# Exchanging which engine makes the first and the second low halves, and single-expert loops on ScalarE, SyncE and GpSimd

## The chip, the cores and the metric

The kernel runs on one core of one Trainium2 chip. The metric is the device time of one execution in microseconds. The profile is of one execution on the same core.

## The reference

One step of a hybrid backbone in float32, for 128 context tokens and 512 latent tokens (640 in all, 5 tiles of 128), width 1024, two layers. Layer 0: a bidirectional gated DeltaNet, then a dense SwiGLU of width 2816. Layer 1: a pooling mixer, then a SwiGLU with 8 experts of width 1408, of which each token takes two. What matters here:

```python
def swiglu(h, w_gu, w_down):
    gate, up = jnp.split(h @ w_gu, 2, axis=-1)
    return (jax.nn.silu(gate) * up) @ w_down

def moe_swiglu(h, router_w, w_gu, w_down):
    probs = jax.nn.softmax((h @ router_w).astype(jnp.float32), axis=-1)
    top_p, top_i = lax.top_k(probs, TOP_K)
    ...
    for e in range(N_EXPERTS):
        y = y + gates[..., e:e + 1] * swiglu(h, w_gu[e], w_down[e])
    return y
```

## The kernel before

Each engine runs one instruction stream written by hand, ordered by semaphores alone. `ffn(l)` exists once on each engine: `ffn(0)` is the dense layer, cut into two "experts" of width 1408 with all 5 tiles each, `ffn(1)` the routed layer with 8 experts. The routed tokens are scattered into tiles by expert, and an expert has `n` tiles, a number read from a table into a register (1, 2, 2, 1, 2, 1, 2 and 3 here, 14 in all); `c` counts the tiles done before it.

**The product.** Matmuls run in the one-pass float32 format (fp32r), and accuracy comes from splitting each operand into a high part (a copy rounded to fp32r) and a low part (the rest). Each product is three matmuls, high x high, high x low, low x high (lines 1109 to 1111).

**The weights.** An expert's weights come in 18 slots `k` (12 for gate and up, 6 for down) of 1 MB, each of two halves `s`, first and second; `m = 2k + s` numbers the 36 halves. SyncE fills a ring of 3 slots (`wring`, line 431), two DMAs a half, once the low part of that half three slots earlier is done. ScalarE copies a half into `whi` (`high`, line 1733, and line 1758 for the halves of the next expert), a ring of 4 halves: `high_after(m)` waits until TensorE has finished half m and then copies half m + 4. Then the low half, `wlo = wring - whi`, is made by VectorE for the first halves (line 2295) and by GpSimd for the second ones (line 1301). It counts up `slot_split[l][s]`, on which TensorE waits to use the half and SyncE to refill it.

**The order on each engine.** The gate and up product of an expert runs in six groups `j` of four halves. ScalarE: `high_after(4j)`, `h_high` of the group before (the transposed hidden values, line 1777), `high_after(4j+1)`, `high_after(4j+2)`, `silus`, `high_after(4j+3)`. VectorE: `h_low` of the group before, `low(2j+2)`, `products` (Silu times up), `low(2j+3)`, where the argument is the slot. Then the down product, 12 halves `m`: at odd m VectorE makes the low half of slot 14 + m//2. In `ffn(0)` VectorE also adds each tile's result to the residual (`add_y`, lines 2251 and 2253), at m = 5 and m = 11, behind that `low`, and TensorE needs these banks for the tiles from the third on of what comes next (its waits on `y_copied`). In `ffn(1)` ScalarE copies results out (`y_out`, lines 1803 and 1805) and, with VectorE, prepares the next expert's tokens, which ScalarE loads in the middle of the gate and up product (`load_tokens`, line 1764, after j = 1).

**The loops.** In `ffn(1)`, TensorE and ScalarE loop over 4 pairs of experts (lines 1187 and 1869), VectorE over 8 experts (line 2391); SyncE and GpSimd have all experts written out one after the other. ScalarE's pair loop opens with a Silu of a few numbers that nobody reads (line 1870), in front of which its table is loaded.

Of the kernel before, what the change touches and what calls it, by code (L numbers as in the profile page):

```python
# [30 lines left out]
T = 5  # L31
# [98 lines left out]
def backbone(nc, A, out_prompt, out_sample, out_state, mod_dram, xs_dram, ys_dram, xpark, combo_dram):  # L130
    with ExitStack() as ctx:
# [198 lines left out]
        slot_split = [[sem(f"slot_split_{half}{l}") for half in ("first", "second")] for l in range(2)]  # L330
# [73 lines left out]
        def _(sp):  # L404
# [177 lines left out]
            def moe_fill(e, k):  # L582

                expert_fill(1, e, k, gu1[e], A["moe_w_down"][0][e], (0, FE))
# [17 lines left out]
            for e in range(1, 8):  # L602
                for k in range(18):
                    moe_fill(e, k)
# [675 lines left out]
        def _(pool):  # L1280
# [11 lines left out]
            def low_halves(l):  # L1292
# [3 lines left out]
                def low(k, e):  # L1296
                    nk = half_rows(k, 1)
                    w = 256 if k in (10, 11) else 512
                    hs = (2 * k + 1) % HALVES
                    pool.wait_ge(S["slot_hi"], hi_count(l, 2 * k + 1, e))  # L1300
                    pool.tensor_tensor(wlo[:, hs, 0:nk, 0:w], wring[:, ring_p.slot(k), 2:2 + nk, 0:w],  # L1301
                                       whi[:, hs, 0:nk, 0:w].bitcast(F32), ALU.subtract).then_inc(slot_split[l][1], 1)
                for e in range(8 if l else 2):
                    for k in range(18):
                        low(k, e)
# [4 lines left out]
            for l in range(2):  # L1310
                pool.sem_inc(slot_split[l][1], RING)
# [170 lines left out]
        def _(act):  # L1482
# [239 lines left out]
            def ffn(l):  # L1722
# [114 lines left out]
                def expert(e, n, c):  # L1837

                    n2 = T
                    for j in range(6):  # L1840
# [7 lines left out]
                        if l and j == 1:  # L1848
                            n2 = next_count(act, e)
                            load_tokens(n2, c + n)  # L1850
# [14 lines left out]
                    return n2  # L1865

                if l:
                    rn, rc = expert_counts(act, n0)
                    with act.Fori(0, 4) as pair:
                        act.activation(ss[:, bass.ds(pair, 1), 0:1], ss[:, bass.ds(pair + 4, 1), 0:1], ACT.Silu)  # L1870
                        for i in range(2):
                            n, c = this_expert(act, rn, rc)
                            n2 = expert(2 * pair + i, n, c)
                            next_expert(act, rn, rc, n, n2)
# [23 lines left out]
        def _(dve):  # L1898
# [6 lines left out]
            for l in range(2):  # L1905
                for n in ("hTl_ready", "xTl_ready"):
                    dve.sem_inc(F[l][n], 1)
                dve.sem_inc(slot_split[l][0], RING)
# [378 lines left out]
            def ffn(l):  # L2287
                f = F[l]
                ring_v = ring_of[l]
                def low(k, e):  # L2290

                    w = 256 if k in (10, 11) else 512
                    hs = 2 * k % HALVES
                    dve.wait_ge(S["slot_hi"], hi_count(l, 2 * k, e))
# [311 lines left out]
```

## Time and profile before

| | |
|---|---|
| time, median of 3 runs (lowest, highest) | 2285.71 us (2283.95, 2286.37) |
| the profiled execution: its own time, its span | 2283.95 us, 2282.1 us |
| mean granted TensorE clock | 0.944 of full |
| busy share of the span: TensorE, VectorE, ScalarE, GpSimd | 89%, 42%, 32%, 34% |
| dense layer `ffn(0)` | from about 870 to 1360 us |
| routed layer `ffn(1)` | from about 1470 to 2230 us |

Engines in the profile: PE is TensorE's matmuls and PEld its weight loads, DVE is VectorE, ACT ScalarE, POOL GpSimd, SP SyncE; a q behind the name is the engine's sequencer. "idle before <- X" names what ended an engine's idle time; "issue" is time in which it waited for nothing that the profile shows. Shares over the whole span mix stages with different limits, so stretches are read by themselves.

### The profile page before, as it was taken

How to read it: one execution, taken by the hardware profiler on the slowest of the kernel's cores; microseconds unless marked ns; L12 is line 12 of the kernel's file. 1: busy time of each engine (PE TensorE's matmuls, PEld its weight loads, DVE VectorE, ACT ScalarE, POOL GpSimd, SP SyncE). 2: the span in 40 equal slices, each digit the busy share in tenths (PEclk: the TensorE clock that was granted, in tenths of full speed). 3: DMA queues.
4: the chain of work that ended last, by engine and by line, in shares of the span. 5: the costliest groups of instructions: out<-in, count | busy, mean ns of one | idle time of the engine just before them, and what ended most of it. 6: DMA issues, size and time to landing. Idle time of an engine off the chain costs nothing. (4 is left out here: it accounts for less than half of the span.)

```text
span 2282.1 us, 38499 instructions
## 1 busy us (share of the span) xinstructions
PE 2029.0 (89%) x14354; PEld 1532.4 (67%) x14355; DVE 958.3 (42%) x1618; ACT 725.9 (32%) x1193; POOL 772.2 (34%) x474
## 2 busy tenths in 40 slices
PE   4998999999998798999999989399999899899990
PEld 2545776777676546878788867367776677677870
DVE  3203665666566355423222247353333433432226
ACT  0112332333233102222122201164445545544331
POOL 0006224422443112212121233275355645543324
PEclk7899999999999899999999998599999999999995
DMA  7113233223321514224322421586658758765344
GB/s 252 56 37 105 79 106 124 80 72 104 124 80 62 198 52 153 93 88 137 99 94 85 162 92 56 185 279 213 188 184 264 245 181 255 247 197 171 106 162 152
DMA packets 257563, 320.58 MB, mean 140 GB/s; under 512 B 25417, under 2 KB 197713, under 8 KB 257323
## 3 DMA queue, kind: packets, MB, share of 16 engines
q1 hardware_dynamic: 242315, 285.01, 39.0%
q10 hardware_dynamic: 10976, 17.49, 2.2%
q0 software_dynamic: 4032, 14.68, 1.8%
q8 instruction: 175, 2.87, 0.5%
q14 instruction: 65, 0.53, 0.1%
HBM read 284.45 MB, written 32.65 MB: 139 GB/s over the span
## 5 line engine op out<-in xcount | busy, mean ns | idle before, releaser
L1301 POOL TENSOR_TENSOR wlo<-wring,whi 128x1024 fp32r<-128x1024 f32 x182 | 461.0, 2536 | 781.7 <-ACT whi L1733 711.6
L1109 PE MATMUL pp<-whi,xTh 128*128 128x512 f32 (+1 forms) x1152 | 449.7, 390 | 37.5 <-issue 11.6
L1733 ACT ACTIVATE whi<-wring 128x1024 fp32r<-128x1024 f32 (+1 forms) x328 | 318.8, 980 | 454.8 <-PE pp L1111 375.2
L1111 PE MATMUL pp<-wlo,xTh 128*128 128x512 f32 (+1 forms) x1152 | 434.0, 377 | 0.0
L1110 PE MATMUL pp<-whi,xTl 128*128 128x512 f32 (+1 forms) x1152 | 433.6, 376 | 0.0
L2295 DVE TENSOR_TENSOR wlo<-wring,whi 128x1024 fp32r<-128x1024 f32 x182 | 227.3, 1249 | 229.4 <-ACT whi L1733 141.9
L1109 PEld LDWEIGHTS pp<-whi,xTh 128*128 128x128 f32 x1152 | 220.4, 191 | 93.3 <-issue 28.7
L1111 PEld LDWEIGHTS pp<-wlo,xTh 128*128 128x128 f32 x1152 | 219.9, 191 | 40.4
L1110 PEld LDWEIGHTS pp<-whi,xTl 128*128 128x128 f32 x1152 | 220.8, 192 | 34.9
L1109 PE MATMUL pp<-whi,hTh 128*128 128x512 f32 x528 | 212.7, 403 | 8.5 <-DVE ybuf L2251 3.9
L728 PE MATMUL pp<-xT,wring 128*128 128x512 f32 x384 | 206.5, 620 | 2.6 <-ACT scratch L1534 2.0
L1111 PE MATMUL pp<-wlo,hTh 128*128 128x512 f32 x528 | 206.6, 391 | 0.0
L1110 PE MATMUL pp<-whi,hTl 128*128 128x512 f32 x528 | 206.4, 391 | 0.0
L2308 DVE TENSOR_TENSOR hTl<-pp,hTh 128x256 f32 (+1 forms) x144 | 57.9, 402 | 272.4 <-ACT hTh L1777 272.4
L2320 DVE TENSOR_TENSOR hbuf<-hbuf,pp 128x256 f32<-128x256 f32 (+1 forms) x144 | 57.3, 399 | 260.8 <-ACT hbuf L1788 260.8
L1343 POOL TENSOR_TENSOR x<-x,cmd 128x320 f32<-128x320 f32 x96 | 83.2, 884 | 185.8 <-DVE x L2017 116.2
L732 PEld LDWEIGHTS pp<-xT,wring 128*128 128x128 f32 x384 | 73.5, 192 | 93.2 <-issue 93.2
L1109 PEld LDWEIGHTS pp<-whi,hTh 128*128 128x128 f32 x528 | 99.6, 189 | 35.0 <-DVE ybuf L2251 5.6
L1111 PEld LDWEIGHTS pp<-wlo,hTh 128*128 128x128 f32 x528 | 99.4, 188 | 21.7
L1110 PEld LDWEIGHTS pp<-whi,hTl 128*128 128x128 f32 x528 | 99.7, 189 | 18.4
L1600 ACT ACTIVATE x<-pp 128x320 f32<-128x320 f32 (+1 forms) x96 | 37.5, 434 | 184.5 <-PE pp L833 184.3
L1777 ACT ACTIVATE hTh<-pp 128x256 f32 (+1 forms) x144 | 52.6, 365 | 135.8 <-PE pp L1082 135.8
(291 smaller groups left out, 2675.0 us busy)
## 6 DMA issues: line engine op xcount, KB each, us to landing
wring<-in_moe_w_gu SPq DMA_DIRECT2D x320, 256.0 KB, 3.8
wring<-in_ada_w SPq DMA_DIRECT2D x80, 512.0 KB, 4.8
wring<-in_moe_w_down SPq DMA_DIRECT2D x160, 256.0 KB, 3.5
wring<-in_ffn_w_gu SPq DMA_DIRECT2D x80, 256.0 KB, 3.1
wring<-in_dn_w_in SPq DMA_DIRECT2D x96, 128.0 KB, 3.4
wring<-in_ffn_w_down SPq DMA_DIRECT2D x40, 256.0 KB, 3.0
expert_in<-zeros SPq DMA_DIRECT2D x36, 256.0 KB, 3.3
wring<-in_ada_w SPq DMA_DIRECT2D x32, 256.0 KB, 5.2
```

Source lines behind the costliest of these rows:

```text
L728: mm = pe.matmul(bank(b0), w[:, k, :], xT[:, k, 0:512], start=(k == 0), stop=(k == KD - 1))
L732: mm = pe.matmul(bank(b1)[:, 0:P], w[:, k, :], xT[:, k, 512:NT], start=(k == 0), stop=(k == KD - 1))
L1109: pe.matmul(out, hi[:, c0 + c, tt], wh, start=(first and c == 0), stop=False)
L1110: pe.matmul(out, lo[:, c0 + c, tt], wh, start=False, stop=False)
L1111: mm = pe.matmul(out, hi[:, c0 + c, tt], wl, start=False, stop=(last and c == nk - 1))
L1301: pool.tensor_tensor(wlo[:, hs, 0:nk, 0:w], wring[:, ring_p.slot(k), 2:2 + nk, 0:w], whi[:, hs, 0:nk, 0:w].bitcast(F32), ALU.subtract).the ...
L1343: pool.tensor_tensor(per_block(offd[:, d, :]), per_block(adiag[:, d, :]), diag_bc(LEVEL + lv, d), ALU.mult)\
L1733: act.activation(whi[:, hs, 0:nk, 0:w], wring[:, ring_v.slot(k), 2 * s:2 * s + nk, 0:w], ACT.Copy)\
L1777: act.activation(hTh[:, 2 * j:2 * j + nk, bass.ds(t * P, P)], bank(7)[:, 0:nk * P].rearrange("p (k t) -> p k t", k=nk), ACT.Copy)\
L2295: dve.tensor_tensor(wlo[:, hs, :, 0:w], wring[:, ring_v.slot(k), 0:2, 0:w], whi[:, hs, :, 0:w].bitcast(F32), ALU.subtract).then_inc(slot_s ...
L2308: dve.tensor_tensor(hTl[:, 2 * j:2 * j + nk, bass.ds(t * P, P)], bank(7)[:, 0:nk * P].rearrange("p (k t) -> p k t", k=nk), hTh[:, 2 * j:2 ...
L2320: dve.tensor_tensor(hbuf[:, t, 0:w], hbuf[:, t, 0:w], bank(b)[:, w:2 * w], ALU.mult)\
```

## The change

- The low parts change hands: GpSimd makes those of the first halves (`2k`), VectorE those of the second halves (`2k + 1`). VectorE's `low` now takes the number of the half, and its calls stand where they stood, so each waits for the copy of the half behind the one before.
- ScalarE's loop runs over 8 single experts, without the Silu that nobody reads; `load_tokens` moves from the middle of an expert to its beginning.
- SyncE's fills of experts 1 to 7 and GpSimd's low halves become loops, with addresses and semaphore counts worked out in registers.

```diff
--- before.py
+++ after.py
@@ -327,7 +327,7 @@
                                           "down_ps", "half_done", "y_copied", "y_out", "xs_in", "xsT_ps",
                                           "xTh_ready", "xTl_ready") if l or n not in ("xs_in", "y_out")} for l in range(2)]
 
-        slot_split = [[sem(f"slot_split_{half}{l}") for half in ("first", "second")] for l in range(2)]
+        slot_split = [[sem(f"slot_split_{who}{l}") for who in ("pool", "dve")] for l in range(2)]
         yg_in = [sem(f"yg_in{t}") for t in range(T)]
 
         def cmat(m, n=0):
@@ -581,7 +581,9 @@
 
             def moe_fill(e, k):
 
-                expert_fill(1, e, k, gu1[e], A["moe_w_down"][0][e], (0, FE))
+                expert_fill(1, e, k, gu1[e] if isinstance(e, int) else gu1[bass.ds(e, 1)].rearrange("a k n -> (a k) n"),
+                            A["moe_w_down"][0][e] if isinstance(e, int) else
+                            A["moe_w_down"][0][bass.ds(e, 1)].rearrange("a f d -> (a f) d"), (0, FE))
 
             for split in slot_split[0]:
                 sp.wait_ge(split, 36 + RING)
@@ -599,7 +601,7 @@
                 sp.dma_start(xpark[t * P:(t + 1) * P, :], x[:, t, :]).then_inc(S["x_parked"], 16)
             for k in range(3, 18):
                 moe_fill(0, k)
-            for e in range(1, 8):
+            with sp.Fori(1, 8) as e:
                 for k in range(18):
                     moe_fill(e, k)
             ring.base += 144
@@ -1294,13 +1296,12 @@
                 ring_p = ring_of[l]
 
                 def low(k, e):
-                    nk = half_rows(k, 1)
                     w = 256 if k in (10, 11) else 512
-                    hs = (2 * k + 1) % HALVES
-                    pool.wait_ge(S["slot_hi"], hi_count(l, 2 * k + 1, e))
-                    pool.tensor_tensor(wlo[:, hs, 0:nk, 0:w], wring[:, ring_p.slot(k), 2:2 + nk, 0:w],
-                                       whi[:, hs, 0:nk, 0:w].bitcast(F32), ALU.subtract).then_inc(slot_split[l][1], 1)
-                for e in range(8 if l else 2):
+                    hs = 2 * k % HALVES
+                    pool.wait_ge(S["slot_hi"], hi_count(l, 2 * k, e))
+                    pool.tensor_tensor(wlo[:, hs, :, 0:w], wring[:, ring_p.slot(k), 0:2, 0:w],
+                                       whi[:, hs, :, 0:w].bitcast(F32), ALU.subtract).then_inc(slot_split[l][0], 1)
+                with pool.Fori(0, 8 if l else 2) as e:
                     for k in range(18):
                         low(k, e)
                 if l:
@@ -1308,7 +1309,7 @@
                         low(k, 8)
 
             for l in range(2):
-                pool.sem_inc(slot_split[l][1], RING)
+                pool.sem_inc(slot_split[l][0], RING)
             pool.wait_ge(S["pool_const"], 2)
 
             def gate_masks(h):
@@ -1836,7 +1837,9 @@
 
                 def expert(e, n, c):
 
-                    n2 = T
+                    if l:
+                        n2 = next_count(act, e)
+                        load_tokens(n2, c + n)
                     for j in range(6):
                         high_after(4 * j, e, c, n)
                         if j:
@@ -1845,9 +1848,6 @@
                         high_after(4 * j + 2, e, c, n)
                         silus(c * 6 + n * j, n, j)
                         high_after(4 * j + 3, e, c, n)
-                        if l and j == 1:
-                            n2 = next_count(act, e)
-                            load_tokens(n2, c + n)
                     for m in range(12):
                         high_after(24 + m, e, c, n)
                         if m == 0:
@@ -1862,16 +1862,14 @@
                                 xs_high(c + n, t2, g, 7)
                         if m in (5, 11):
                             y_out(c, n, m // 6)
-                    return n2
+                    return n2 if l else None
 
                 if l:
                     rn, rc = expert_counts(act, n0)
-                    with act.Fori(0, 4) as pair:
-                        act.activation(ss[:, bass.ds(pair, 1), 0:1], ss[:, bass.ds(pair + 4, 1), 0:1], ACT.Silu)
-                        for i in range(2):
-                            n, c = this_expert(act, rn, rc)
-                            n2 = expert(2 * pair + i, n, c)
-                            next_expert(act, rn, rc, n, n2)
+                    with act.Fori(0, 8) as e:
+                        n, c = this_expert(act, rn, rc)
+                        n2 = expert(e, n, c)
+                        next_expert(act, rn, rc, n, n2)
                 else:
                     for e in range(2):
                         expert(e, T, T * e)
@@ -1905,7 +1903,7 @@
             for l in range(2):
                 for n in ("hTl_ready", "xTl_ready"):
                     dve.sem_inc(F[l][n], 1)
-                dve.sem_inc(slot_split[l][0], RING)
+                dve.sem_inc(slot_split[l][1], RING)
 
             def add_mod(b, out):
 
@@ -2287,13 +2285,15 @@
             def ffn(l):
                 f = F[l]
                 ring_v = ring_of[l]
-                def low(k, e):
-
+                def low(m, e):
+
+                    k = m // 2
+                    nk = half_rows(k, 1)
                     w = 256 if k in (10, 11) else 512
-                    hs = 2 * k % HALVES
-                    dve.wait_ge(S["slot_hi"], hi_count(l, 2 * k, e))
-                    dve.tensor_tensor(wlo[:, hs, :, 0:w], wring[:, ring_v.slot(k), 0:2, 0:w],
-                                      whi[:, hs, :, 0:w].bitcast(F32), ALU.subtract).then_inc(slot_split[l][0], 1)
+                    hs = m % HALVES
+                    dve.wait_ge(S["slot_hi"], hi_count(l, m, e))
+                    dve.tensor_tensor(wlo[:, hs, 0:nk, 0:w], wring[:, ring_v.slot(k), 2:2 + nk, 0:w],
+                                      whi[:, hs, 0:nk, 0:w].bitcast(F32), ALU.subtract).then_inc(slot_split[l][1], 1)
 
                 def xs_low(i, t, g, b):
                     dve.wait_ge(f["xTh_ready"], 2 * (i + t) + (g + 2))
@@ -2337,11 +2337,11 @@
                             for g in range(2):
                                 xs_low(0, t - 2, g, 6 + g)
                         if t == 3:
-                            low(0, 0)
-                    low(1, 0)
+                            low(1, 0)
+                    low(3, 0)
                 else:
                     for k in range(2):
-                        low(k, 0)
+                        low(2 * k + 1, 0)
                     n0 = dve.value_load(tbl[0:1, 0, 0:1], min_val=1, max_val=T)
                     for g in range(2):
                         xs_low(0, 0, g, 6 + g)
@@ -2356,9 +2356,9 @@
                     for j in range(6):
                         if j:
                             h_low(c * 6 + n * (j - 1), n, j - 1)
-                        low(2 * j + 2, e)
+                        low(4 * j + 5, e)
                         products(c * 6 + n * j, n, j)
-                        low(2 * j + 3, e)
+                        low(4 * j + 7, e)
                         if l and j == 1:
                             n2 = next_count(dve, e)
                         if l == 0 and e == 0 and j < 3:
@@ -2368,7 +2368,7 @@
                             mid_rows()
                     for m in range(12):
                         if m % 2 and (l or e == 0 or m < 8):
-                            low(14 + m // 2, e)
+                            low(28 + m, e)
                         if m == 0:
                             h_low(c * 6 + n * 5, n, 5)
                         if l == 0 and (m == 5 or m == 11 and e == 0):
```

## Rows read from the trace of the kernel before

**Rows 1.** page of the whole execution, its first part
```profile
PE 2029.0 (89%) x14354; PEld 1532.4 (67%) x14355; DVE 958.3 (42%) x1618; ACT 725.9 (32%) x1193; POOL 772.2 (34%) x474
```

**Rows 2.** three experts; us, then busy us per engine, granted clock, DMA share, GB/s
```profile
1478.90:1539.40 60.50, 54.99 (x234) 40.80 (x235) 29.75 (x33) 40.08 (x53) 41.66 (x17) 0.96 0.80 259
...
1539.40:1639.40 100.00, 97.97 (x462) 79.15 (x460) 36.33 (x48) 48.92 (x69) 48.61 (x19) 1.00 0.67 210
...
1740.00:1803.00 63.00, 53.58 (x234) 39.62 (x232) 30.14 (x34) 40.42 (x55) 44.60 (x18) 0.97 0.88 285
```

**Rows 3.** waits of TensorE in the three one-tile experts; total, times, longest
```profile
PE pp L1109 <- POOL wlo L1301: 3.2, 8, 0.6
...
PE pp L1109 <- POOL wlo L1301: 5.3, 7, 2.5
...
PE pp L1109 <- POOL wlo L1301: 4.5, 6, 2.1
```

**Rows 4.** instructions of lines 1301 and 2295 over the routed experts
```profile
L1301 POOL TENSOR_TENSOR wlo<-wring,whi x144: 1294/2668/3392, 1485.6 to 2225.8; 128x1024 fp32r<-128x1024 f32 x112, 128x512 fp32r<-128x512 f32 x32
...
L2295 DVE TENSOR_TENSOR wlo<-wring,whi x144: 679/1225/2727, 1483.1 to 2223.7; 128x1024 fp32r<-128x1024 f32 x128, 128x512 fp32r<-128x512 f32 x16
```

**Rows 5.** timeline in the dense layer; start, duration, idle before in brackets
```profile
1072.76 0.68 DVE L2251 TENSOR_TENSOR ybuf<-pp,ybuf 128x512 f32<-128x512 f32 x1
...
1073.93 1.06 ACT L1733 ACTIVATE whi<-wring 128x1024 fp32r<-128x1024 f32 x1 [2.34 <-PE pp L1111]
...
1076.54 0.50 PE L1109 MATMUL pp<-whi,hTh 128*128 128x512 f32 x1
...
1079.35 0.50 PE L1109 MATMUL pp<-whi,hTh 128*128 128x512 f32 x1 [1.15 <-DVE ybuf L2251]
...
1112.01 0.68 DVE L2251 TENSOR_TENSOR ybuf<-pp,ybuf 128x512 f32<-128x512 f32 x1
...
1120.08 0.79 PE L1109 MATMUL pp<-whi,xTh 128*128 128x512 f32 x1 [4.23 <-DVE ybuf L2251]
...
1324.36 0.79 PE L1109 MATMUL pp<-whi,hTh 128*128 128x512 f32 x1 [2.75 <-DVE ybuf L2251]
```

**Rows 6.** stretch around TensorE's wait at 1120
```profile
1119.00:1126.00 7.00, 5.92 (x14) 4.66 (x15) 1.61 (x3) 0.00 (x0) 0.00 (x0) 0.51 0.33 115
```

**Rows 7.** line 1869 of ScalarE's loop, from 1642 to 1650
```profile
L1869 ACTq COMPARE_BRANCH  x1: 45/45/45, 1642.9 to 1642.9; - x1
...
L1869 ACTq FUSED_REGOPS  x1: 83/83/83, 1646.9 to 1646.9; - x1
```

**Rows 8.** timeline of ScalarE behind that jump
```profile
1649.19 1.28 ACT L1870 ACT_TABLE_LOAD   x1 [7.39 <-issue]
```

**Rows 9.** line 2391 of VectorE's loop, from 1639 to 1640
```profile
L2391 DVEq COMPARE_BRANCH  x1: 56/56/56, 1639.0 to 1639.0; - x1
...
L2391 DVEq FUSED_REGOPS  x1: 170/170/170, 1639.4 to 1639.4; - x1
```

**Rows 10.** DMA queues of one pair's time, 1643 to 1806; packets, MB, share
```profile
q14 instruction: 9, 0.07, 0.2%
```

**Rows 11.** timeline of ScalarE, token load of the first expert
```profile
1495.60 1.45 ACTq L1764 DMA_DIRECT2D x<-expert_in  x2
```

**Rows 12.** timeline of ScalarE, first weight copy of experts 2, 4 and 6
```profile
1543.81 1.06 ACT L1733 ACTIVATE whi<-wring 128x1024 fp32r<-128x1024 f32 x1 [1.44 <-PE pp L1111]
...
1743.43 2.95 ACT L1733 ACTIVATE whi<-wring 128x1024 fp32r<-128x1024 f32 x3 [1.30 <-PE pp L1111]
...
1911.85 2.95 ACT L1733 ACTIVATE whi<-wring 128x1024 fp32r<-128x1024 f32 x3 [2.13 <-PE pp L1111]
```

**Rows 13.** timeline of TensorE, its waits early in experts 3, 4 and 6
```profile
1653.04 0.49 PE L1109 MATMUL pp<-whi,xTh 128*128 128x512 f32 x1 [2.11 <-DVE wlo L2295]
...
1745.89 0.49 PE L1109 MATMUL pp<-whi,xTh 128*128 128x512 f32 x1 [1.19 <-DVE wlo L2295]
...
1914.31 0.77 PE L1109 MATMUL pp<-whi,xTh 128*128 128x512 f32 x1 [2.01 <-DVE wlo L2295]
```

## The prediction

> **What bounds the kernel now.** I read the busy shares first: TensorE is busy 89% of the span, its weight loads aside no other engine over 42% [rows 1]. Then the table of stretches by expert. An expert whose tokens fill two tiles takes 100.0 us with TensorE busy 97.97 of it, so 50 us a tile; experts of one tile take 60.5 and 63.0 us (a third one 63.3), with TensorE busy 55.0 and 53.6 and the DMA engines at 0.80 and 0.88 of their time [rows 2]. The routed experts hold 1, 2, 2, 1, 2, 1, 2 and 3 tiles (the order in which result tiles are copied out shows it). So the change can only win in the three one-tile experts, some 11 us over a tile's 50 in each, and can lose wherever TensorE runs out of prepared weights. Last I read TensorE's waits inside the one-tile experts: on GpSimd's low halves 3.2, 5.3 and 4.5 us, 13.0 in all [rows 3]; on VectorE's low halves far less.
>
> **The swap of the low halves.** A 128x1024 subtraction takes GpSimd 2.67 us and VectorE 1.23 us (medians) [rows 4]; the number of each stays. ScalarE's copies of the second halves come later than of the first, behind the copies of hT and behind the Silus, so the slow engine now stands behind the slower copy; after the change it stands behind the earlier one. That could end at most the 13.0 us of waits on GpSimd, and at least nothing, since the DMA engines are at 0.88 of their time and parts of those waits lead back to late weights. I take 5 us off, a bit under half, for that load; the token load that leaves the middle of ScalarE's order (below) is in it.
>
> **VectorE's order in the dense layer, a loss.** `low` at odd m of the down product now waits for the copy that ScalarE makes after the step m itself, not the one before, and add_y stands behind it at m = 5 and m = 11. At m = 5 of the first expert VectorE begins add_y at 1072.76; ScalarE's copy that it would wait for ends at 1074.99 (1073.93 + 1.06), the subtraction takes 1.23 more, so add_y begins at 1076.3, 3.5 us later [rows 5]. TensorE waits there for the third and fourth tile's add_y and stood idle 1.15 us. The third tile's multiply would end at 1076.3 + 2 x 1.51 + 0.7 = 1080.0 (1.51 is the step from one tile's multiply to the next, two instructions of 0.7 with their gaps), where TensorE now starts that tile at 1076.5: 3.5 idle instead of 1.15, +2.3. At m = 11 add_y moves likewise from 1112.01 to 1115.5; the fifth tile's multiply ends at 1115.5 + 4 x 1.51 + 0.7 = 1122.2 where TensorE now starts at 1120.08, +2.2. At m = 5 of the second expert (2.75 idle now) the same shift less a disturbed instruction of VectorE gives +1.7. Sum +6.2. Cover is gone here: all five tiles' products come faster than VectorE adds them. The granted clock was 0.51 over the seven us around the 4.23 us wait [rows 6], the lower level, 1.2 GHz, after TensorE had stood idle; it cost half of them, 3.4 us. It also fell at the 2.75 us wait, for 3.4 us only (the matmul behind it took 0.79 us, the one behind the 1.15 us wait 0.50 [rows 5]). The new 3.5 us wait should drop it too: I take 1.7, between nothing and 3.4. Dense layer: **+7.9**, bounds +4 to +10.
>
> **ScalarE's loop, the large term.** Its loop over pairs jumps back three times between experts. The branch at 1642.9 is followed by the loop's first instruction at 1646.9, 4.0 us later, and the next comes at 1649.1; the idle of the engine is 7.39 us, with "issue" as releaser: it waits for nothing but its own code [rows 7, 8]. (The branches and first instructions of the other two stand 4.1 and 5.1 us apart and the second instruction 4.0 and 3.4 behind; both parts together 6.2, 8.1 and 8.5.) VectorE's loop over single experts jumps back in 0.4 us (1639.0 to 1639.4) [rows 9]. Within a pair ScalarE goes on at once. After the change ScalarE jumps back seven times, so what matters is whether a one-expert body stays in its code buffer. In the compiled program of before, VectorE's body has 190 instructions, ScalarE's pair 692, so one expert some 345. In one pair's time the code queue of these engines moved 9 packets, 0.07 MB [rows 10], so pieces of 8 KB, 128 instructions of 64 bytes. Where the static stretches cross such pieces, a fetch of the piece ahead stands in the trace; by these crossings ScalarE's loop starts on the last instruction of a piece (hence the two waits one instruction apart) and a one-expert body touches that piece and three more, with a fifth fetched ahead. VectorE's touches three, with a fourth ahead, and hits; the pair touches seven and misses. So the buffer holds four to six pieces, and I take four: one of the five is lost each time. Likeliest is that only the first piece is refetched, 4.0 us; bounds 0.4 (VectorE's) and 7.6 (the mean of the three, both fetches).
>
> What is queued behind: at the top now also stands the token load, a register read and one DMA per tile of the next expert. In the middle of the order the DMAs of two tiles take 1.45 us [rows 11], with the read ahead of them I take 2.0 (1.5 for one tile). Then the copy 1.06, GpSimd's low half 2.67 and gaps: 3.9 until TensorE can go on. TensorE itself has four halves ready. Without the new delays the first copies of experts 2, 4 and 6 start at 1543.8, 1743.4 and 1911.9 [rows 12]. TensorE has used its four halves at 1550.2 (1539.4 + 4 halves of 100/36 us), at 1744.7 and at 1912.3 (its starts less its idle) [rows 13].
> - Expert 2: 1543.8 + 6.0 + 3.9 = 1553.7, a new wait of 3.5.
> - Expert 3: 1642.9 + 4.0 + 1.8 (the load and 0.3 of steps) + 3.9 = 1652.6 against 1650.9, 1.7 for the 2.11 of now: -0.4.
> - Expert 4 (one tile): 1753.3 against 1744.7, 8.6 for 1.2 now: +7.4.
> - Expert 6 (one tile): 1921.8 against 1912.3, 9.5 for 2.0 now: +7.5.
> - Experts 5, 7 and 8: TensorE's own jump, which stays, or the third tile covers it: 0.
>
> Sum +18, and three waits long enough to drop the clock at 3.4 each, less 1.7 that a drop at expert 6 costs now: +8.5. **+26.5** in all. With 0.4 instead of 4.0 the waits change by 0, -2.1, +3.8, +3.8 and the clock by +5.1: +11. With 7.6, 3.6 more at each of four, 1.4 at expert 8 and one drop more: +46.
>
> The rule that bears on this is in the Trainium skill, "Runtime: NRT & Kernel Launch", section "Instruction fetch mechanics": most engines hold 512 instructions, refilled in blocks, and a taken branch out of the resident window fetches its target before going on. The trace agrees that a jump can stall so (4.0 us) and that a short body does not. Read by size alone, 345 instructions fit in 512 and the loop would never stall, which is the rival below that is worked out from VectorE's 0.4 us.
>
> **The small terms.** ScalarE's table load (1.28 us [rows 8]) stood at the top of each pair, four times; without the dummy Silu I expect one per expert ahead of the first Silu, where ScalarE mostly waits for TensorE anyway: +1, bounds -5 and +5. SyncE's loop with computed addresses: register work ahead of each DMA is hidden while SyncE waits for a free slot; nothing, and +3 if the one-tile experts feel it (an estimate, 0.06 us at each of their 54 slots). Its body, of little over VectorE's length, should stay in its buffer. GpSimd's loop of 18 subtractions is short: nothing. Its first low half of the dense layer now comes after its roots, at 866, well before TensorE's first product can start: nothing.
>
> **Sum** against the profiled execution (span 2282.1, its own time 2283.95, 1.8 under the median of 2285.7): 7.9 - 5 + 26.5 + 1 = +30.4, so a span of 2312.5 and, from the median, **2316 us**.
>
> **Rivals and chances.** What can be told from no change is about 0.2%, 4.6 us.
> - Likeliest (0.44), one refetch at each jump of ScalarE: 2316 (2305 to 2327).
> - Two refetches, as now (0.22): the buffer is emptied by the miss; for it speaks that today both pieces are fetched, against it that both would be missing anyway. 7.9 - 5 + 46 + 1 = +50: 2336.
> - The body stays resident (0.22): for it VectorE's 0.4 us, against it the fifth piece. 7.9 - 5 + 11 + 1 = +15: 2301.
> - Not slower (0.12): the body stays resident and the swap takes all that waits on GpSimd, 13.0, with the 1.45 us of token DMAs that leave the middle of each of three experts, 4.4 more: 7.9 + 11 + 1 - 17.4 = +2.5, 2288. It decides from the point where a one-tile expert falls from 60 to 63 us to under 57; as these experts run at up to 0.88 of the DMA engines this is hard. Somewhat under half of it falls below 2281: faster 0.05, same 0.07.
>
> Slower 0.88. The range leaves out most of the last case and the tail of the second: 2291 to 2338.
>
> **What would show it.** In the profile after: ScalarE idle by "issue" for 4 us or more at seven places, or under 1 us (then the resident case); TensorE waits of about 3.5, 8.6 and 9.5 us at the start of experts 2, 4 and 6, each with a lower granted clock; in the dense layer waits of about 3.5, 6.4 and 4.5 us on add_y; fewer waits on GpSimd in the one-tile experts, of 55 to 60 us without the start. It would be wrong if the compiled loop of ScalarE starts one instruction later (then four pieces fit), or if a code buffer holds five.

## The result, and the profile after

| | before | after |
|---|---|---|
| median of the timed runs (us) | 2285.9 (2284.0 to 2286.4, 4 runs) | 2336.2 (2334.4 to 2341.8, 4 runs) |
| span of the profiled execution (us) | 2282.1 | 2331.4 |
| mean granted clock of TensorE | 0.944 | 0.937 |

The ratio is 1.0225, with a 95% interval from 1.0210 to 1.0239: slower by 50 us. The forecast was 2316 in a range of 2291 to 2338, so the direction and the range held and the size did not. 2336 is the number of the second case, the one given 0.22; that it is met to the microsecond is luck, as the account below shows.

The first part of the page, the line of all engines. It answers to [rows 1]:

```profile
PE 2035.3 (87%) x14354; PEld 1540.3 (66%) x14355; DVE 1004.7 (43%) x1618; ACT 740.5 (32%) x1201; POOL 751.1 (32%) x474
```

TensorE does the same 14354 matmuls in nearly the same busy time, 6 us more, in a span 49 us longer. The loss is idle time of TensorE, and its waits say where. The same stretches as in [rows 2], experts 1, 2 and 4, and expert 6:

```profile
1483.90:1547.50 63.60, 55.98 (x237) 43.07 (x237) 41.48 (x33) 42.85 (x55) 45.45 (x17) 0.93 0.83 262
1547.50:1658.40 110.90, 99.90 (x458) 80.39 (x458) 39.45 (x48) 50.95 (x71) 44.26 (x19) 0.95 0.61 186
1762.00:1838.70 76.70, 53.45 (x239) 41.05 (x237) 46.60 (x35) 45.99 (x59) 50.28 (x19) 0.91 0.79 253
1941.40:2019.60 78.20, 53.80 (x238) 41.15 (x236) 45.91 (x35) 46.22 (x59) 50.32 (x19) 0.91 0.78 244
```

Expert 2 took 100.0 us and takes 110.9, and the DMA share falls from 0.67 to 0.61: nothing is short of bandwidth. Experts 4 and 6 go from 68.9 and 68.5 us (first matmul to first matmul) to 76.7 and 78.2. Expert 1, ahead of which ScalarE makes no jump back, is only 2.4 us longer.

The timeline of TensorE, the long waits in the dense layer and at the start of experts 2, 4 and 6:

```profile
1078.67 0.50 PE L1111 MATMUL pp<-whi,hTh 128*128 128x512 f32 x1 [3.34 <-DVE ybuf L2249]
...
1123.07 0.79 PE L1111 MATMUL pp<-whi,xTh 128*128 128x512 f32 x1 [6.38 <-DVE ybuf L2249]
...
1328.67 0.50 PE L1111 MATMUL pp<-whi,hTh 128*128 128x512 f32 x1 [4.38 <-DVE ybuf L2249]
...
1566.77 0.79 PE L1111 MATMUL pp<-whi,xTh 128*128 128x512 f32 x1 [8.02 <-POOL wlo L1302]
...
1779.88 0.79 PE L1111 MATMUL pp<-whi,xTh 128*128 128x512 f32 x1 [12.28 <-POOL wlo L1302]
...
1960.11 0.79 PE L1111 MATMUL pp<-whi,xTh 128*128 128x512 f32 x1 [13.13 <-POOL wlo L1302]
```

The first three answer to [rows 5]: 3.34, 6.38 and 4.38 us where 1.15, 4.23 and 2.75 stood, and 3.5, 6.4 and 4.5 were forecast. The other three answer to [rows 13]. GpSimd is named, but it waits for ScalarE. Two views of ScalarE show for what. First line 1869 (its loop) and line 395 (the read of the next expert's count, which follows at once) around the jump to expert 2, then the timeline behind the jump:

```profile
L1869 ACTq COMPARE_BRANCH  x1: 45/45/45, 1550.2 to 1550.2; - x1
L1869 ACTq FUSED_REGOPS  x1: 148/148/148, 1555.4 to 1555.4; - x1
...
L395 ACTq TENSOR_LOAD <-tbl x1: 297/297/297, 1559.2 to 1559.2; - x1
```

```profile
1560.19 1.33 ACTq L1765 DMA_DIRECT2D x<-expert_in  x2
1561.87 1.28 ACT L1734 ACT_TABLE_LOAD   x1 [12.94 <-issue]
1563.16 2.95 ACT L1734 ACTIVATE whi<-wring 128x1024 fp32r<-128x1024 f32 x3
```

Read from the top: the jump at 1550.2, 5.2 us of nothing, one instruction, nothing again until 3.8 us after its start, then the token load (from the read to the table load 2.7 us), then a table load of 1.28 us, and only then the first weight copy, 13 us after the jump. In [rows 12] that copy began at 1543.81, 4.4 us after TensorE began the expert; now it begins 15.7 us after. The same two gaps stand at all seven jumps: the first 5.22, 4.75, 3.84, 4.67, 4.93, 4.31 and 4.33 us (mean 4.6), the second 3.8, 2.3, 2.3, 4.7, 2.1, 4.4 and 2.2 (mean 3.1). Together 7.7 us a jump.

The lines that answer to [rows 4] and [rows 6], the low halves of the routed experts and the stretch behind the longest dense wait:

```profile
L1302 POOL TENSOR_TENSOR wlo<-wring,whi x144: 1284/2392/3401, 1489.4 to 2273.0; 128x1024 fp32r<-128x1024 f32 x128, 128x512 fp32r<-128x512 f32 x16
```

```profile
L2295 DVE TENSOR_TENSOR wlo<-wring,whi x144: 691/1242/3417, 1490.5 to 2275.0; 128x1024 fp32r<-128x1024 f32 x112, 128x512 fp32r<-128x512 f32 x32
```

```profile
1123.00:1130.00 7.00, 6.93 (x20) 5.55 (x21) 0.70 (x2) 0.16 (x1) 0.00 (x0) 0.63 0.01 2
```

The number of the subtractions is as before, and the medians have changed little (GpSimd's was 2.67 us). VectorE's median hides something, though: 49 of its 144 subtractions now take over 2 us, where 5 did, and their busy time went from 183 to 238 us (see e2). The clock falls behind a wait of 6.38 us as it did behind 4.23. It also falls behind the wait of 12.28 us, as forecast for such waits; the stretch around it:

```profile
1779.00:1786.00 7.00, 6.12 (x20) 4.90 (x21) 4.94 (x4) 4.94 (x7) 6.10 (x3) 0.68 0.62 186
```

### The profile page after: what moved, and what is told of

The parts are those of the page before. It is cut to its first block and busy times, and to the rows that moved or that the text cites. A ratio compares the mean times of both kernels' runs of the same rounds, so it can differ in the third digit from the quotient of the medians.

```text
span 2331.4 us, 39860 instructions
## 1 busy us (share of the span) xinstructions
PE 2035.3 (87%) x14354; PEld 1540.3 (66%) x14355; DVE 1004.7 (43%) x1618; ACT 740.5 (32%) x1201; POOL 751.1 (32%) x474
## 5 line engine op out<-in xcount | busy, mean ns | idle before, releaser
L1302 POOL TENSOR_TENSOR wlo<-wring,whi 128x1024 fp32r<-128x1024 f32 x182 | 439.5, 2421 | 844.9 <-ACT whi L1734 779.3
L2295 DVE TENSOR_TENSOR wlo<-wring,whi 128x1024 fp32r<-128x1024 f32 x182 | 282.2, 1554 | 364.0 <-ACT whi L1734 300.3
```

What stands on the lines that cost most here:

```text
L1302: pool.tensor_tensor(wlo[:, hs, :, 0:w], wring[:, ring_p.slot(k), 0:2, 0:w], whi[:, hs, :, 0:w].bitcast(F32), ALU.subtract).then_inc(slot_ ...
L2295: dve.tensor_tensor(wlo[:, hs, 0:nk, 0:w], wring[:, ring_v.slot(k), 2:2 + nk, 0:w], whi[:, hs, 0:nk, 0:w].bitcast(F32), ALU.subtract).then ...
```

## The experiments

All experiments ran beside the kernel before, which stood at 2284.7 to 2286.5 us in the three groups. Where ScalarE's loop starts is counted in the compiled program, in pieces of 128 instructions: in the changed kernel it runs from the last instruction of piece 6 to piece 9.

**e4, one idle instruction.** The changed kernel with

```diff
+            act.sem_inc(S["cond_ready"], 1)
             act.wait_ge(S["route_step"], 2)
```

ahead of the loop. The semaphore is not read again. The body now starts on the first instruction of piece 7 and ends in piece 9.

> The changed kernel with one idle ScalarE instruction (an increment of a semaphore nobody waits for any more) ahead of the routed layer, so that ScalarE's loop of 347 instructions starts on the first instruction of an 8 KB piece and touches three pieces instead of four. Code-buffer theory (a buffer of four pieces, one of them taken by the fetch ahead): the jumps back fall from about 8.6 to 0.4 us, and the time from 2336 to about 2301 (2294 to 2308). Rival, that the loop over single experts or the token load costs what it costs wherever the code lies: 2336, within 5.

Measured: 2298.8 us (2297.8 to 2303.0), ratio 1.0045 (1.0029 to 1.0062). One instruction more, 37.4 us less. Line 1869 and line 395 at the same jump:

```profile
L1869 ACTq COMPARE_BRANCH  x1: 45/45/45, 1554.4 to 1554.4; - x1
L1869 ACTq FUSED_REGOPS  x1: 148/148/148, 1554.7 to 1554.7; - x1
...
L395 ACTq TENSOR_LOAD <-tbl x1: 876/876/876, 1554.9 to 1554.9; - x1
```

The jump takes 0.3 us and the second gap is gone too. But for that one increment nothing in what the engine does differs, only where its code lies. That a loop of this length is slow wherever it lies is excluded.

**e6, 45 idle instructions.** The same line 45 times. The body begins on instruction 44 of piece 7 and ends in piece 10: four pieces again, but with 84 of its instructions in the first.

> The same with 45 such instructions, all executed where ScalarE waits for the router: the loop then starts in the middle of a piece and touches four. Code-buffer theory: jumps back as slow as in the changed kernel, 2336, within 5. Rival, that any padding or later start helps: like the run with one instruction, about 2301.

Measured: 2318.8 us (2314.5 to 2320.3), ratio 1.0128 (1.0110 to 1.0146). The stall is back, and yet the time misses the expected one by 17 us. The same line again:

```profile
L1869 ACTq COMPARE_BRANCH  x1: 45/45/45, 1553.4 to 1553.4; - x1
L1869 ACTq FUSED_REGOPS  x1: 148/148/148, 1559.5 to 1559.5; - x1
```

6.1 us for the first gap (4.2 to 5.3 at the other six), and the read of line 395 follows at 1559.7: no second gap. So the two gaps are priced apart: the first costs 20 us over the seven jumps (e6 less e4), the second 17 (changed kernel less e6).

The trace has the fetches themselves, as packets of 8 KB on queue 14, which carries the code of ScalarE and of other engines. All of them over the routed experts, in the changed kernel, in e6 and in e4:

```profile
q14 instruction: 42, 0.34, 0.1%
```

```profile
q14 instruction: 41, 0.34, 0.2%
```

```profile
q14 instruction: 7, 0.06, 0.0%
```

35 more in the changed kernel than in e4 is five for each of the seven jumps: the four pieces of the body and one ahead. A jump back that misses has the whole body fetched anew, in e6 too (34 more). What differs is where the engine stands. In the changed kernel one packet comes between the branch and the first instruction, and the next one only behind that instruction. In e6, where the loop starts 84 instructions before the end of a piece, two packets come ahead of the first instruction, at all seven jumps, and nothing is left to wait for behind it.

**e7, the pair loop back.** The changed kernel with ScalarE's old loop:

```diff
-                    with act.Fori(0, 8) as e:
-                        n, c = this_expert(act, rn, rc)
...
+                    with act.Fori(0, 4) as pair:
+                        act.activation(ss[:, bass.ds(pair, 1), 0:1], ...)
+                        for i in range(2):
```

> The changed kernel, with ScalarE's loop over single experts made a loop over pairs again (token load still at the head of each expert, and the Silu ahead of each pair back). By the code-buffer theory the pair's body is fetched again at three back jumps instead of seven, at experts 2, 4 and 6, and its later fetches lie in straight code: experts 1, 3, 5 and 7 lose their extra wait, and about half of the 37 us that one idle instruction gave back comes back here: 2312 us (2305 to 2320). If the cost were of the loop's turns as such and not of fetched code, it would halve as well, but no stall of 4 us would be seen at the back jumps that stay; if it were the exchange or the token load, the time stays near 2336 us.

Measured: 2306.0 us (2305.3 to 2306.4), ratio 1.0093 (1.0077 to 1.0108). It is within the expected range: first gaps of 4.88, 3.22 and 3.61 us at the three jumps that remain, each with its second gap, and no jump at the experts in between.

**e1, only ScalarE's single loop, on the kernel before** (the token load stays in the middle), and **e10, the same with one idle instruction ahead.**

> The kernel before with ScalarE's loop over 8 single experts alone (no dummy Silu, the token load still in the middle). Code-buffer theory: 8.6 us at each jump back, new TensorE waits of about 6 us at expert 2, 10 more at experts 4 and 6, clock +10: about 2323 (2312 to 2330). Rival (the exchange is what costs): 2286 to 2292.

> The kernel before, with ScalarE's loop over pairs of experts made a loop over single experts (token load in its old place, no Silu ahead) and one idle ScalarE instruction ahead of the loop, so that its body starts on the first instruction of a piece. It differs from the run e1 by that one instruction. By the code-buffer theory all eight bodies run from the buffer: no stall at any back jump, and the 22 us that e1 lost come back; the three back jumps of the pair loop, which miss in the kernel before, no longer do either, so 2282 to 2288 us. If the loop over single experts costs by itself (the registers of each turn, or tables loaded again), 2290 to 2305 us.

Measured: e1 2308.5 us (2308.4 to 2312.4), ratio 1.0095 (1.0078 to 1.0112); e10 2290.4 us (2286.2 to 2292.4), ratio 1.0018 (1.0006 to 1.0031). e1 missed its range low by 4 us. e10 lies 2 us above the range of a body that stays resident and just inside the one of its rival (2290 to 2305), in which tables are loaded again. The one instruction is worth 18 us here and 37 in the changed kernel. That a delay of ScalarE costs more where the token load and GpSimd's slower subtraction stand behind it would explain this; it was not tested by itself. What e10 still loses shows in the timeline of ScalarE at the start of expert 4, which answers to the second of [rows 12]:

```profile
1744.49 1.28 ACT L1733 ACT_TABLE_LOAD   x1 [1.59 <-PE pp L1111]
1745.78 2.95 ACT L1733 ACTIVATE whi<-wring 128x1024 fp32r<-128x1024 f32 x3
1748.75 1.28 ACT L1788 ACT_TABLE_LOAD   x1
```

Two table loads an expert, the first ahead of a plain copy, on whose low half TensorE then waits (2.77 us in e10, 1.19 before). Before, the start of expert 4 had none. The groups of table loads over the routed experts (times, busy, mean ns, idle before them), first of the kernel before, then of e10:

```profile
L1870 ACT ACT_TABLE_LOAD x4 | 5.1, 1283 | 27.3 <-issue 27.3
```

```profile
L1733 ACT ACT_TABLE_LOAD x8 | 10.3, 1283 | 30.1 <-PE pp L1111 27.8 <-issue 2.3
L1788 ACT ACT_TABLE_LOAD x8 | 10.3, 1283 | 0.1
```

4 have become 16. The dummy Silu that the change removed looked useless; with it one load a pair was enough, at the pair's head. Straight code does without it: in e12 (below), eight experts written out and no such Silu, one load is left in all:

```profile
L1788 ACT ACT_TABLE_LOAD x1 | 1.3, 1283 | 0.0
```

**e8, the token load back in the middle** of the changed kernel:

```diff
-                    if l:
-                        n2 = next_count(act, e)
-                        load_tokens(n2, c + n)
...
+                        if l and j == 1:
+                            n2 = next_count(act, e)
+                            load_tokens(n2, c + n)
```

> The changed kernel, with the token load of ScalarE put back behind the second block of an expert, as in the kernel before, and nothing else. In the changed kernel the load's issue takes some 2.5 us ahead of the first copy of each expert, on top of the refetch. My theory: at the starts where TensorE waited for that copy's followers (experts 2, 3, 4, 5, 6 and 7) it comes back nearly whole in the one-tile ones and by part in the others, 8 to 14 us in all: about 2325 us (2320 to 2330). Rival: the load only filled time in which ScalarE would have waited for code or for a slot: 2336 us, no change.

Measured: 2326.0 us (2325.0 to 2330.8), ratio 1.0177 (1.0146 to 1.0208): 10.1 us less, as expected. The load stands behind both gaps in ScalarE's order, so it lengthens the chain to the first copy: the waits of TensorE for GpSimd over the routed experts are 50.2 us in e8 and 63.1 in the changed kernel.

**e2, the exchange of the low halves alone, on the kernel before.** VectorE's and GpSimd's parts of the diff, without any loop.

> The kernel before with the exchange of the low halves alone (GpSimd first halves, VectorE second halves and its shifted waits), all loops as before. My theory: +7.9 in the dense layer by the later add_y, -5 (0 to -13) in the one-tile experts: 2289 (2281 to 2294). Rival, that GpSimd on the first halves is what costs, as the profile's waits on GpSimd suggest: 2310 to 2336.

Measured: 2298.8 us (2297.0 to 2307.7), ratio 1.0059 (1.0041 to 1.0076). It missed: 12 us lost, not 3. The dense layer, from the start of its first product to that of its last, takes 492.4 us (874.0 to 1366.4) instead of 486.5 (873.4 to 1359.9), 5.9 more: the dense waits. The routed layer takes 753.1 us instead of 745.7, 7.4 more. Expert by expert the trace does not place these 7.4: the first and the third are 3.4 and 3.5 us longer, but in e3, which leaves the halves alone, they differ from before by 1.3 and 1.6 as well. The waits of TensorE over the routed layer do. First before, then in e2 (line 1109 is the product; line 1073 brings in the next expert's tokens and waits for their low part, `xTl`):

```profile
PE pp L1109 <- POOL wlo L1301: 12.9, 21, 2.5
...
PE pp L1109 <- DVE wlo L2295: 7.6, 10, 2.1
PE pp L1073 <- DVE xTl L2301: 5.5, 9, 1.1
```

```profile
PE pp L1109 <- POOL wlo L1300: 29.0, 19, 4.5
PE pp L1073 <- DVE xTl L2302: 10.3, 12, 1.3
PE pp L1109 <- issue: 6.8, 5, 5.0
```

The longest wait on GpSimd, 4.5 us, is the one at TensorE's own jump to expert 7, where "issue" stood for 5.24 before. Without it the waits on low halves went from 20.5 us (12.9 + 7.6) to 24.5, 4.0 more, where up to 5 was to be won, and the waits for the tokens' low part went from 5.5 to 10.3, 4.8 more.

*The low halves.* The starts of experts 3, 4 and 6, which answer to [rows 13]:

```profile
1665.42 0.49 PE L1109 MATMUL pp<-whi,xTh 128*128 128x512 f32 x1 [4.03 <-POOL wlo L1300]
...
1760.93 0.49 PE L1109 MATMUL pp<-whi,xTh 128*128 128x512 f32 x1 [2.35 <-POOL wlo L1300]
...
1928.74 0.78 PE L1109 MATMUL pp<-whi,xTh 128*128 128x512 f32 x1 [2.35 <-POOL wlo L1300]
```

4.03, 2.35 and 2.35 us stand where 2.11, 1.19 and 2.01 stood, 3.4 more. The timeline at the start of expert 6 shows why: ScalarE's first copy for the expert, and GpSimd's and VectorE's subtractions behind the first two:

```profile
1925.12 2.95 ACT L1732 ACTIVATE whi<-wring 128x1024 fp32r<-128x1024 f32 x3 [1.30 <-PE pp L1111]
1926.25 5.67 POOL L1300 TENSOR_TENSOR wlo<-wring,whi 128x1024 fp32r<-128x1024 f32 x2 [3.08 <-ACT whi L1732]
1927.15 2.53 DVE L2296 TENSOR_TENSOR wlo<-wring,whi 128x1024 fp32r<-128x1024 f32 x1 [2.90 <-ACT whi L1732]
```

TensorE uses the halves in order and runs out of prepared ones here. GpSimd begins at 1926.25, and 2.5 us later, at 1928.74, TensorE goes on. Before, VectorE began its subtraction of the same half at 1912.94, and TensorE went on at 1914.31 [rows 13], 1.4 us later. So the half that is urgent after the expert's first copy now waits for the slow engine.

*The tokens' low part.* In the down product VectorE's subtraction at odd m stands ahead of it and now waits for a later copy, as in the dense layer. And VectorE's full-size subtractions have become slower. First before, then in e2 (busy us, mean ns):

```profile
L2295 DVE TENSOR_TENSOR wlo<-wring,whi 128x1024 fp32r<-128x1024 f32 x128 | 170.9, 1335 | 147.5 <-ACT whi L1733 87.4 <-ACT whi L1758 45.6 <-issue 14.3
```

```profile
L2296 DVE TENSOR_TENSOR wlo<-wring,whi 128x1024 fp32r<-128x1024 f32 x112 | 192.0, 1716 | 171.1 <-ACT whi L1732 130.6 <-ACT whi L1757 40.5
```

The slow ones are those that run beside a subtraction of GpSimd: in e2 the 74 low halves of VectorE that overlap none take at most 1.23 us, the 52 that overlap one by over 1 us take 2.43 us in the mean. Before, 22 did so. How the 4.8 us divide between the later copy and the slower subtraction was not separated.

**e9, the dense order mended.** In the changed kernel, at m = 5 and 11:

```diff
-                            low(28 + m, e)
...
                             for t in range(T):
                                 add_y(e, m // 6, t)
+                            low(28 + m, e)
```

> The changed kernel, with the low half of block m = 5 and 11 of the dense layer done on VectorE behind the two additions of the output instead of ahead of them, and nothing else. My theory: the three dense waits of TensorE for VectorE (3.34, 6.38 and 4.38 us) go back to about what they were before (1.15, 4.23 and 2.75): 6 to 8 us less, 2329 us (2327 to 2332). Rival: the low half is then late by two additions, 1.2 us each for two tiles and more, and TensorE waits for it instead: 2336 us or up to 5 us more.

Measured: 2326.3 us (2322.3 to 2331.8), ratio 1.0176 (1.0141 to 1.0211): 9.9 us less, more than the 6 to 8 expected. The waits of TensorE in the dense layer from 1000 to 1340, first in the changed kernel, then in e9:

```profile
PE pp L1111 <- DVE ybuf L2249: 14.1, 3, 6.4
```

```profile
PE pp L1111 <- DVE ybuf L2249: 6.0, 5, 3.4
```

The 6.0 is even below the 8.1 of the kernel before, where VectorE's subtraction also stands ahead of the additions. The dense layer, from the start of its first product to that of its last, takes 482.3 us, 10.0 less than in the changed kernel (492.3) and 4.2 less than before.

**e13, both repairs** (e4 and e9) in the changed kernel.

> The changed kernel with both repairs: one idle ScalarE instruction ahead of the loop (run e4) and the low halves of blocks 5 and 11 of the dense layer behind the additions (run e9). If the two are independent their gains add: 2336 less 37 less 10, 2289 us (2286 to 2292), within 0.3% of the kernel before. What is left would be the exchange in the one-tile experts and the token load with its table load ahead of the first copy.

Measured: 2288.8 us (2284.3 to 2293.8), ratio 1.0018 (1.0007 to 1.0029). The two add up: 2336.2 - 37.4 - 9.9 = 2288.9.

**e3, the loops of SyncE and GpSimd alone, on the kernel before.**

> The kernel before, with SyncE's eight experts and GpSimd's two and eight experts made into loops, and nothing else of the change. My theory: these loops cost nothing, since SyncE's bodies wait for free slots of the ring and GpSimd's loop body is 38 instructions: 2286 us (2283 to 2289). Rival: SyncE's back jump (a body of some 236 instructions) holds back the loads of the next expert's weights by a refetch, and the one-tile experts 2, 4 and 6 wait for them: 5 us at each of three, about 2300 us.

Measured: 2286.3 us (2284.2 to 2292.7), ratio 1.0001 (0.9986 to 1.0016). Nothing, as expected.

**e11 and e12, a version that beats both.** e11 is the kernel before with its own `low(14 + m // 2, e)` moved behind the additions, like e9. e12 is e11 with the pair loops of TensorE and of ScalarE written out:

```diff
-                    with pe.Fori(0, 4) as pair:
+                    for pair in range(4):
...
-                    with act.Fori(0, 4) as pair:
...
+                    for e in range(8):
```

> The kernel before, with the low half of blocks 5 and 11 of the dense layer done on VectorE behind the additions instead of ahead of them. Three waits of TensorE on ybuf (1.15, 4.23, 2.75 us) shrink by up to one 1.23 us subtraction each, somewhat less where the subtraction now comes late: 2283 us (2281 to 2285). Rival: the low half becomes the later one and nothing is won, 2286 us.

> Run e11 with the loops over pairs of experts of TensorE and of ScalarE written out as straight code (eight experts each). In the kernel before, TensorE stands at its own back jump for 4.97 us at 1807.98 and 5.24 us at 1975.20 with no releaser shown, and ScalarE for 4.0 to 5.1 us at three. If these are fetches after a jump, straight code takes them away: 8 to 14 us less than e11, about 2273 us (2269 to 2277). Rival: straight code is fetched no faster than it is run, or the waits for the low halves take the place of the jumps: within 3 us of e11.

Measured: e11 2282.2 us (2277.0 to 2286.7), ratio 0.9989 (0.9979 to 0.9999), a gain at the edge of what can be told; e12 2267.9 us (2261.3 to 2269.2), ratio 0.9919 (0.9904 to 0.9934), 17 us under the kernel before and 68 under the changed one, and 1 us below its expected range: 14.3 us less than e11. TensorE's own jump in the kernel before, and the same place in e12:

```profile
1807.98 0.79 PE L1109 MATMUL pp<-whi,xTh 128*128 128x512 f32 x1 [4.97 <-issue]
```

```profile
1801.76 0.47 PE L1109 MATMUL pp<-whi,xTh 128*128 128x512 f32 x1
```

TensorE's waits with the releaser "issue" over the routed experts (total, times, longest), in the kernel before and in e12:

```profile
PE pp L1109 <- issue: 11.6, 6, 5.2
```

```profile
PE pp L1109 <- issue: 0.2, 1, 0.2
```

In this run straight code of these lengths costs no wait; what stalled was the jumps. How the 14.3 us divide between TensorE's loop and ScalarE's was not separated.

## Why the prediction was right in part

The experiments split the 50 us. Times are medians; by the intervals of the ratios a row is good to 3 or 4 us, and the two rows "of it" are read from single traces.

| part | forecast, likeliest | measured | from |
|---|---|---|---|
| dense order and exchange together | +2.9 | +12.3 | e2 |
| of it the dense layer | +7.9 | +5.9 | length of the dense layer, e2 |
| of it the exchange in the routed experts | -5 | +7.4 | length of the routed layer, e2 |
| ScalarE's loop with its body resident, token load, table load | +12 | 0 | e4 less e2 |
| refetches at seven jumps | +15.5 (26.5 less 11) | +37.4 | after less e4 |
| loops of SyncE and GpSimd | 0 | 0 | e3 |
| sum | +30.4 | +50 | |

**The number of refetches, the step that failed first.** The forecast took one refetch a jump as likeliest ("one of the five is lost each time"), and set against the other case that in the pair loop both pieces would be missing anyway. The changed kernel's trace shows the engine standing for two at every jump, and the 42 packets say that all five pieces come again, not one. The forecast had priced the case of two in full: 7.6 us for both together, measured 7.7; and with 3.6 us more its waits at experts 2, 4 and 6 become 7.1, 12.2 and 13.1, measured 8.02, 12.28 and 13.13. By its own bounds two refetches cost 35 us over a resident body (46 less 11); measured 37.4. So the mechanism and this price held, and the weight was on the wrong branch. The trace of the kernel before could not decide it, since its pair loop touches seven pieces and the second one would be missing either way; that one piece only is lost was a guess.

**What keeps the body from fitting.** The forecast said that the body misses because it touches four pieces with a fifth fetched ahead, and that it would be wrong if the loop started one instruction later. e4 made just that start and the stalls went; e6 put the body across four pieces in another way and the first stall came back. Both fit a buffer of four pieces, of which one holds what is fetched ahead; the size itself was not measured in another way. The Trainium skill, "Runtime: NRT & Kernel Launch", section "Instruction fetch mechanics", gives a window of 512 instructions refilled in blocks, with a stall when a taken branch leaves it: a body of some 345 instructions that jumps back in 0.3 us from one start and in 4.6 plus 3.1 us from another agrees with it only if blocks are counted and not instructions. The block that the section gives, 16 KiB or 256 instructions, does not agree: ScalarE's code comes here in packets of 8 KB, and in whichever way blocks of 256 are laid, the changed kernel or e6, which stall, would touch no more of them than e4, which does not. Here the measured 128 decides.

**The exchange, wrong in sign.** "-5" rested on the idea that the slow engine should stand behind the earlier copy. That fails at the start of an expert, where the copy itself is late and what follows it lies on the path: VectorE's 1.23 us there became GpSimd's 2.4, and the three starts lost 3.4 us. The forecast also priced that VectorE's subtraction waits for a later copy in the dense layer, but had no term for it in the routed one, where the tokens' low part stands behind it (4.8 us), and took VectorE's 1.23 us as unchanged. The one-tile experts did not come down to the forecast 55 to 60 us; in e2 the three take 64.6, 68.8 and 68.2 us from first matmul to first matmul, where before they took 61.2, 68.9 and 68.5.

**The dense layer, right but for the clock.** The waits came as 3.34, 6.38 and 4.38 us against 3.5, 6.4 and 4.5; their sum grew by 6.0 us where 6.2 was forecast. The layer grew by 5.8 us in the changed kernel and 5.9 in e2, so the 1.7 us for the clock at the first wait is not seen: the matmul behind it takes 0.50 us, not the 0.79 of the lower level. That e9 wins more than the term is because it also takes away part of what the kernel before lost there, as its length of the dense layer shows.

**Token load and table load.** With a resident body the forecast had +12 for them and the clock behind them, and e4 equals e2. This is a balance, not nothing: e4 also has no jump that misses, where e2 has three. Without refetches no run shows a price of the token load; on top of two it cost 10.1 us (e8). The forecast put the table load ahead of the first Silu, in time that ScalarE waits; it came there and also ahead of the first copy, on the path. How much it alone costs was not separated: e10, which has the 16 table loads without refetches and without the token load at the head, is 4.5 us above the kernel before, and in return it no longer misses at three jumps. e7 less e4, 7 us, is what three misses cost less what 12 table loads cost, but the routed layers of the two traces are of one length (755.5 and 756.2 us), so this is no firm number.

**Why 2336 all the same.** The second case adds 7.9 - 5 + 46 + 1. Measured stand about 6 for the dense layer, 7 for the exchange where -5 stood, and 37 for loop, loads and refetches together where 47 stood. Two errors of 10 to 12 us, one each way, took each other away. One slip in the working is small: TensorE uses up its four halves in expert 2 at 1539.4 + 4 x 100/36 = 1550.5, not 1550.2.

## What to carry to other kernels

Before making a loop shorter or longer, count in the compiled program how many code pieces its body touches and where it starts. When a body is on the edge of fitting, one idle instruction ahead of it can be worth more than the whole edit, and a long body that cannot fit may be better written out. And when two engines share a job in halves, look first at who makes the half that is needed first after a delay, at what stands behind each half in its engine's order, and at whether the two now work at the same time.

## What the runs showed that was not expected

- A miss costs more than the piece that is missing. After a jump back that misses, the whole body is fetched again, five packets of 8 KB a jump, though the loop had run through it one turn before. The second piece held the engine for another 2.1 to 4.7 us where the loop starts on the last instruction of a piece (17 us over seven jumps), and not where it starts 84 instructions before the end of one (e6).
- VectorE's subtractions for low halves take at most 1.23 us where they overlap none of GpSimd's, and 2.43 us in the mean where they overlap one by over 1 us (e2).
- Removing an activation that nobody reads, with the loop over single experts, took the table loads from 4 to 16, of 1.28 us each, eight of them ahead of an expert's first copy (e10); in straight code without it there is one (e12).
- TensorE stands 5 us at a back jump of its own as well; written out, the same 5140 instructions a pair run on with no gap in the trace (e12).
